# Five x places in the output projection, earlier norm loads, and second-batch value weights in the FFN places

### What does this kernel compute?

```python
h = rms_norm(x, norm1_g)
cb, cc, cv, fq, fk, fv, xq, ga, gb, gc, ff = split_cols(h @ w_in)
y_conv = cb * (causal_conv3(cc * cv) + conv_b)
y_fox = forgetting_attention(rms_norm(fq), rms_norm(fk), fv, log_sigmoid(ff + bias))   # 8 heads of 128
y_xa = memory_cross_attention(rms_norm(xq), rms_norm(mem) @ w_mem_kv)                  # 4 heads of 256
merged = (sigmoid(ga) * (y_conv @ w_br_conv) + sigmoid(gb) * (y_fox @ w_br_fox)
          + sigmoid(gc) * (y_xa @ w_br_xa))
x = x + merged @ w_o
gu = rms_norm(x, norm2_g) @ w_ffn_in
x = x + (silu(gu[..., :D_FF]) * gu[..., D_FF:]) @ w_ffn_out
```

### What does the change do?

Three parts. In the output projection x has five places: the three there were, and `Q0` and `Q1`, which hold the memory branch's keys and values until its last matmul, and later the FFN's residual tiles. The first five x tiles of a batch are asked for ahead of the last merge (about 110 us of matmuls) instead of at the projection's first tiles; tile t + 5 is asked for behind the norm multiply (`xn`) of tile t. The first norm and the memory norm ask for their x two tiles ahead of the norm. The second batch's value weights may take a "Z" place as well as a "B" place.

```diff
 def order_norm1(b):
     for t in range(NT):
-        out.append([("xload", ("1", b, t))] + norm_front(("1", b, t))
+        loads_ = range(3) if t == 0 else range(t + 2, min(t + 3, NT))
+        out.append([("xload", ("1", b, n)) for n in loads_] + norm_front(("1", b, t))
                    + (norm_back(("1", b, t - 1)) if t else []))
...
 def order_mem(b):
-    out = [[("xload", ("m", b, 0))] + norm_front(("m", b, 0)),
-           [("xload", ("m", b, 1))] + norm_front(("m", b, 1)) + norm_back(("m", b, 0)),
+    out = [[("xload", ("m", b, 0)), ("xload", ("m", b, 1))], norm_front(("m", b, 0)),
+           norm_front(("m", b, 1)) + norm_back(("m", b, 0)),
            norm_back(("m", b, 1))]
...
 def order_wo(b):
-    out = [[("xload", ("2", b, 0)), ("xload", ("2", b, 1))] + mms(0) + mms(1) + sums(0)]
+    out = [mms(0) + mms(1) + sums(0)]
     for t in range(NT):
         chunk = []
         if t + 2 < NT:
-            chunk += [("xload", ("2", b, t + 2))] + mms(t + 2)
+            chunk += mms(t + 2)
         if t + 1 < NT:
             chunk += sums(t + 1)
         chunk.append(("xn", ("2", b, t)))
+        if t + 5 < NT:
+            chunk.append(("xload", ("2", b, t + 5)))
...
-        chunks += order_xa(b) + order_merge(b, "xa")
+        chunks += order_xa(b) + [[("xload", ("2", b, t)) for t in range(5)]] + order_merge(b, "xa")
...
-        allowed = (W_PLACES[1] if what in ("k", "q") else W_PLACES[0] + W_PLACES[2] if what in ("fg", "fu", "fo")
-                   else W_PLACES[0])
+        allowed = (W_PLACES[1] if what in ("k", "q") else W_PLACES[0] + W_PLACES[2]
+                   if what in ("fg", "fu", "fo") or what == "v" and b else W_PLACES[0])
...
         elif kind == "xload":
-            take(step, "xt", next_of("xt", (0, 1, 2)), ("x1st", k[1:]) if k[0] == "2" else ("xn", k))
+            if k[0] == "2":
+                take(step, "xt", next_of("xt5", range(5)), ("x1st", k[1:]))
+            else:
+                take(step, "xt", next_of("xt3", range(3)), ("xn", k))
...
+        xts += [Q0[:].bitcast(F32), Q1[:].bitcast(F32)]
...
                 if kind == "xload":
+                    if s >= 3:
+                        e.wait_ge(*at("xpv", (b, 3, 3, 1)))
...
                 elif kind == "yload":
-                    e.wait_ge(*at("xpv", (b, 3, 3, 1)))
+                    for t in range(NT - 5, NT):
+                        s_of, stored = xt_value[("x1st", (b, t))]
+                        if s_of >= 3:
+                            e.wait_ge(*at("xn", ("2", b, t)))
+                            e.wait_ge(s_x[s_of], stored)
```

More of the change, by code:

```diff
@@ L500, in build_program @@
     xt_value, yt_value = {}, {}
-    xt_count, yt_count = [0] * 3, [0] * 4
+    xt_count, yt_count = [0] * 5, [0] * 4
     for step in steps:
@@ L529, in build_program @@
         s_w = {p: semaphore(f"dw{p[0]}{p[1]}") for ps_ in W_PLACES for p in ps_}
-        s_x = [semaphore(f"dx{i}") for i in range(3)]
+        s_x = [semaphore(f"dx{i}") for i in range(5)]
         s_y = [semaphore(f"dy{i}") for i in range(4)]
@@ L549, in build_program @@
         W = sb("W", [128, 6 * 2048], BF16)
-        xts = [sb(f"xt{i}", [128, D], F32) for i in range(3)]
+        xts = [sb(f"xt{i}", [128, D], F32)[:] for i in range(3)]
         gt = sb("gt", [128, D], F32)
@@ L678, in sync_program @@
                         e.wait_ge(*at("xn", ("2",) + free[1]))
-                    nc.sync.dma_start(out=xts[s][:], in_=src).then_inc(s_x[s], 16)
+                    if s >= 3:
+                        e.wait_ge(*at("xpv", (b, 3, 3, 1)))
+                    nc.sync.dma_start(out=xts[s], in_=src).then_inc(s_x[s], 16)
                 elif kind == "x1st":
@@ L684, in sync_program @@
                     nc.sync.dma_start(out=out_d[b * S + t * 128:b * S + (t + 1) * 128, :],
-                                      in_=xts[s][:]).then_inc(s_x[s], 16)
+                                      in_=xts[s]).then_inc(s_x[s], 16)
                 elif kind == "yload":
@@ L704, in sync_program @@
                         s_y[s], 16)
-            for s in range(3):
+            for s in range(5):
                 e.wait_ge(s_x[s], xt_count[s])
@@ L950, in scalar_program @@
                         e.wait_ge(*at("tap0", (k[1], 7, 3)))
-                    act(out=junk, in_=xts[s][:], func=AF.Square, accum_out=st[:, 2:3]).then_inc(sem["nsq"], 1)
+                    act(out=junk, in_=xts[s], func=AF.Square, accum_out=st[:, 2:3]).then_inc(sem["nsq"], 1)
                 elif kind == "nln":
@@ L1078, in vector_program @@
                         e.wait_ge(s_x[s], value)
-                    nc.vector.scalar_tensor_tensor(out=xnbs[place[step]][:], in0=xts[s][:],
+                    nc.vector.scalar_tensor_tensor(out=xnbs[place[step]][:], in0=xts[s],
                                                    scalar=slot_of_norm(k)[:, 1:2], in1=gt[:],
```

### What does the profiler show before the change?

One profiled execution on the slowest core, in us unless ns is written; L12 is line 12 of the kernel. 1 busy time (PEld: TensorE's weight loads), 2 busy tenths in 40 slices (PEclk: granted clock), 3 DMA queues, 4 the chain that ended last, 5 costly groups with the idle time before them and its releaser, 6 DMA issues.

```text
span 3170.5 us, 46500 instructions; the slowest of 8 cores (3149.4 to 3170.5 us)
## 1 busy us (share of the span) xinstructions
PE 2969.9 (94%) x16258; PEld 1440.1 (45%) x16258; DVE 1022.6 (32%) x1721; ACT 1293.6 (41%) x2214; POOL 222.6 (7%) x269
## 2 busy tenths in 40 slices
PE   6998999999999899989989999899999998999999
PEld 3454545444444444434434445454444443444444
DVE  3334444223344322122213444442233443221121
ACT  5666666323451333044205666662234513330110
POOL 0000000001000001011000000000010000010110
PEclk9999999999999999999989999999999999999999
DMA  8422201336413877786553121003364127676943
GB/s 171 61 21 28 21 8 14 34 45 84 48 18 41 180 119 117 144 152 123 108 95 41 22 27 21 11 11 34 43 85 48 19 41 180 120 116 135 126 71 105
DMA packets 271536, 228.82 MB, mean 72 GB/s; under 512 B 9258, under 2 KB 241360, under 8 KB 271312
## 3 DMA queue, kind: packets, MB, share of 16 engines
q0 software_dynamic: 236688, 136.35, 36.5%
q1 hardware_dynamic: 33696, 89.14, 8.7%
q10 hardware_dynamic: 928, 0.35, 0.1%
HBM read 328.59 MB, written 33.55 MB: 114 GB/s over the span
## 4 chain that ended last, share of the span: by engine, by line
PE 87%; DMA 5%; DVE 3%; issue 2%; ACT 2%; DVEq 0%; POOL 0%; SPq 0%; ACTq 0%; POOLq 0%
PE bank L820 69%; PE bank_tr L820 6%; PE bank L890 4%; PE bank L873 3%; PE bank L733 3%; DMA xt<-x 2%; DMA W<-w_in 1%; DVE R L1156 1%; DMA out<-xt 1%; DMA W<-w_ffn_out 1%; PE bank_tr L840 1%; PE bank_tr L733 1%; PE bank L898 0%; DVE tmp L1236 0%; ACT pb L1016 0%
## 5 line engine op out<-in xcount | busy, mean ns | idle before, releaser
L820 PE MATMUL bank<-R,W 128*128 128x512 bf16 x4424 | 1045.6, 380 | 12.0 <-ACT tmp L1056 11.2
L820 PEld LDWEIGHTS bank<-R,W 128*128 128x128 bf16 x4424 | 428.8, 98 | 503.6 <-issue 16.6
L1016 ACT ACTIVATE pb<-bank,bias_all 128x512 bf16<-128x512 f32 (+3 forms) x640 | 387.8, 623 | 283.8 <-PE bank L877 143.0
L820 PE MATMUL bank<-VYC,W 128*128 128x512 bf16 (+1 forms) x1600 | 363.5, 371 | 0.0
L820 PE MATMUL bank<-R,VYC 128*128 128x512 bf16 x1472 | 332.1, 381 | 3.0 <-ACT tmp L1056 3.0
L1022 ACT ACTIVATE tmp<-bank 128x512 f32<-128x512 f32 x192 | 114.7, 597 | 460.1 <-PE bank L820 459.9
L1056 ACT ACTIVATE tmp<-bank 128x512 f32<-128x512 f32 x176 | 104.7, 597 | 459.1 <-PE bank L820 458.8
L820 PE MATMUL bank<-W,R 128*128 128x512 bf16 x1024 | 244.0, 394 | 46.3 <-DMA W<-w_in 23.6
L890 PE MATMUL bank<-VYC,pb 128*128 128x129 bf16 x2176 | 229.7, 221 | 51.0 <-DVE tmp L1171 37.0
L1269 DVE TENSOR_TENSOR VYC<-bank,tmp 128x512 bf16<-128x512 f32 x176 | 121.7, 691 | 479.7 <-PE bank L820 395.6
L890 PEld LDWEIGHTS bank<-VYC,pb 128*128 128x128 bf16 x2176 | 171.6, 98 | 188.8 <-issue 70.5
(11 more groups left out here) (117 smaller groups left out, 2613.2 us busy)
## 6 DMA issues: line engine op xcount, KB each, us to landing
xt<-x SPq DMA_DIRECT2D x64, 512.0 KB, 7.1
W<-w_in POOLq DMA_DIRECT2D x64, 512.0 KB, 10.0
VYC<-w_ffn_in POOLq DMA_DIRECT2D x46, 512.0 KB, 13.3
W<-w_ffn_in POOLq DMA_DIRECT2D x42, 512.0 KB, 10.9
out<-xt SPq DMA_DIRECT2D x32, 512.0 KB, 6.9
Q<-out SPq DMA_DIRECT2D x64, 256.0 KB, 3.4
out<-Q SPq DMA_DIRECT2D x64, 256.0 KB, 3.4
W<-w_ffn_out POOLq DMA_DIRECT2D x22, 512.0 KB, 8.2
```

Source lines behind the costliest of these rows:

```text
L820: m = nc.tensor.matmul(out, lhsT=l, rhs=r, start=(i == 0), stop=(i == len(pairs) - 1))
L1016: act(out=pbs[place[step]][:, c0:512], in_=bank[place[("qk", k)]][:, c0:512], func=AF.Exp, scale=SCALE_FOX, bias=bias_all[:, i, h:h + 1]). ...
```

### How long did it take before?

| | |
|---|---|
| time, median of 3 | 3171.57 us (3171.54 to 3283.37) |
| the profiled execution | 3172.04 us |
| its span on the slowest core | 3170.5 us (eight cores: 3149.4 to 3170.5) |
| mean granted TensorE clock of that core | 0.987 |
| PE busy | 2969.9 us (94%) |
| ScalarE, VectorE busy | 1293.6 us (41%), 1022.6 us (32%) |
| chain that ended last: PE, DMA, VectorE, ScalarE | 87%, 5%, 3%, 2% |

### Faster or slower?

Faster: a run takes 1.5% less time than it did.

The changed kernel takes 3127.86 us (3127.73 to 3128.13) against 3171.57 us for the kernel before: a ratio of 0.9852, 95% interval 0.9818 to 0.9886, so about 1.5% faster. Measured once more, on the chip of the last experiment, it took 3128.50 us, ratio 0.9846 (0.9827 to 0.9866). In some executions of every kernel the cores of a die run slower at a lower clock (3590.05 us is such a time of the changed kernel), and every time and ratio in this and the later sections is taken without them (3127.99 and 3174.97 us are the medians with them).

A forecast was written before the change was run, and what follows sets the result against it. TensorE was taken to bound the kernel, busy through 94% of the span. Gains of 20 us (output projections), 9 (FFN input) and 17 (second batch's start) sum to 46, giving 3123 us, between 3104 and 3143.

The forecast's parts named there:

- The parts are separate and add up: Whole kernel: gains of 20, 9 and 17 us sum to 46 us; small waits may add a few.
- The output projections give 20 of 25 us: Both output projections: 13.3 and 12.1 us lost to idle and clock; five places with x landed beforehand return 20.
- is asked for only when an earlier sum has been stored: Output projection, three places: x loads wait for stores, a store, load, store, load chain at 8.36 and 9.48 us.
- SyncE still waits for a store in its queue: Output projections after the change: a store still waits ahead of the next, so 20 of 25 us are counted.
- The turn gives 9 us: FFN input: x load sits behind FFN stores; asked two tiles ahead it has landed, saving 9 us.
- The step between the batches gives 17 us: Second batch's start: value weights get places freed earlier; of 14.4 us idle and 3.8 clock, 17 go.
- Nothing at the kernel's start: Kernel's start: SyncE already ran ahead of the norms, so nothing changes.
- The counter-case: Merge: five x loads, 2.5 MB, delay its weights; new waits of about 28 us per batch, 3182 us; no chance given.

The follow-up runs named there:

- the last experiment: Changed kernel with five x places in the output projection, but x asked for as before, two tiles ahead: 3148.88 us, ratio to the kernel before 0.9904.
- the last measurement: The changed kernel as it is, measured again as yardstick beside the run with five places asked late: 3128.50 us; the kernel before took 3179.31 us there.

### Why was the prediction right, and where it was off?

The change made the kernel 1.5% faster, 3127.86 us against 3171.57, because TensorE's waits for transfers went away in four stretches: about 10 and 13 us in the two output projections, 11 us at the turn from FFN output to FFN input, and 12 us at the step into the second batch, on the slowest cores (44.3 us between the spans of 3170.5 and 3126.2 us). The prediction, 3123 us with 3104 to 3143, named the four stretches and the sum, 46 us.

- *The parts are separate and add up: right by stretch, nearly so by time.* With the value weights put back alone the kernel took 3139.72 us, with the norm loads put back alone 3138.65, with the old projection alone 3142.80; each lost its own stretch and no other. The three losses make 37.6 us of the 43.7 us that the whole change gave (50.8 us on the chip of the last measurement); where the rest is stays open.
- *The output projections give 20 of 25 us: right in size (23.2 us on the slowest cores, 21.2 on middle ones), and right in its step, which was not the whole.* The prediction said that a tile's x "is asked for only when an earlier sum has been stored". The kernel before's slowest core runs so: store, load, add, store, load, 19.5 us for three tiles, for which TensorE needs 11.7. The prediction left out two things. The load also waits for the norm multiply of the place's former tile, and on some cores that comes last: load, add, norm multiply, load, 13.4 us for two tiles on core 4 of the kernel before, for which TensorE needs 7.8. Both waits come from the number of places: with three places and x asked for ahead of the merge the projections took 289.3 and 288.1 us, nearly as before the change (290.3 and 289.9). And the request's position in SyncE's list closes a loop of its own: with five places and the request two tiles ahead, behind an earlier tile's store, load and add take 11.3 us for two tiles, and the projections took 290.9 and 290.2 us. Only both together opened it (280.8 and 278.1 us), since a request five tiles ahead is then bound to an add four tiles before it, and four tiles are 15.6 us of matmuls. With five places, what the first five requests ahead of the merge give and what the distance of five in the loop gives was not measured apart. The DMA page of the Trainium skill ("DMA: Bandwidth & Descriptors", "Anatomy of one DMA") has it that a semaphore wait of a DMA is done by the sequencer that issues it, ahead of dispatch. The trace agrees: with five places and the late request, each load left 0.4 to 0.9 us behind a store that had waited for its sum.
- *"SyncE still waits for a store in its queue": right.* What is left in the first projection of the changed kernel (slowest core) is a chain of stores, each awaited before the next load:

```profile
1044.97 8.06 DMA out<-xt
...
1053.63 10.48 DMA out<-xt
...
1064.66 13.07 DMA out<-Q
...
1077.86 7.10 DMA Q<-x
```

  It costs PE (TensorE) little by now. Its waits there in the kernel before, from 1035 us to 1096, and after, from 1040 to 1110, as total us, times, longest:

```profile
PE bank L820 <- DVE xt L1259: 9.3, 4, 4.5
```

```profile
PE bank L835 <- DVE xt L1274: 1.9, 1, 1.9
PE bank L835 <- ACT R L984: 1.6, 1, 1.6
```

- *The turn gives 9 us: right,* 10.8 on the slowest cores and 14.0 on middle ones. The prediction counted one idle stretch of 7.0 us and its clock. On the slowest cores TensorE waited there three times for ScalarE's SiLU, 11.7 us in all, and now once, 2.5 us; with the norm loads put back alone the three waits are back (10.5 us). A part was lost again on the slowest core: PE waits 3.3 us there for a residual tile that SyncE loads behind eight stores.
- *The step between the batches gives 17 us: the mechanism right, the size 12.0 on the slowest cores.* The value weights had to wait for a place until the last FFN output matmul and landed 16.56 us later; with a place in the FFN part they are asked for some 40 us earlier. The 14.4 us wait of TensorE for them is gone whole, it is back (14.4 us) with the value weights put back alone, and middle cores gain 16.5 us (170.1 to 153.6). The slowest core of the changed kernel loses some of it just ahead, at the last FFN output weights: they land 7.17 us after their issue (4.97 on the slowest core of before), PE waits 3.5 us instead of 1.3, and the next 14 matmuls run at the lower clock (1.2 GHz: 0.43 us each, granted clock 0.52 in this stretch).

```profile
1555.31 5.96 PE L835 MATMUL bank<-W,VYC 128*128 128x512 bf16 x14 [3.53 <-DMA W<-w_ffn_out]
```

  Whether the value loads issued right behind it slow that transfer stays open: its median over eight cores is 5.3 us before, 5.5 after and 5.6 with the value weights put back, which speaks against it, but the two longest (7.17 and 7.10) are both the changed kernel's.
- *Nothing at the kernel's start: right.* The last merge of the first batch starts at 928.72 us against 927.64.
- *The counter-case, that five x loads hold up the weights of the last merge: did not come.* The 512 matmuls of the last merge take 110.52 us in both kernels, in both batches.

So the terms were right within 2 to 5 us each. That the sum came out so close on the slowest cores (46.1 us in the four stretches, 46 predicted) is in part luck: +3 us in the projections and +2 at the turn stood against -5 at the step between the batches. A middle core gained 51.7 us in the four stretches. The slowest core decides the time: the median core's span fell by 50.0 us (3165.6 to 3115.6), the slowest one's by 44.3.

### What carries over to other kernels?

A prefetch needs two distances that are as long as its turn: places to land in, and a position in the issuing engine's list ahead of the waits it would stand behind; either one alone gave 2 us or less of 10 to 12 a projection here. Before adding buffers, follow the repeating loop in the chain, count the tiles that pass per turn, and compare it with the matmuls of as many tiles. Do so on several cores: the slowest core alone showed one of the two waits that kept a place, the store or the norm multiply. Where a load waits for one consumer's last use at a stage boundary, look for places that were freed earlier in the stage: here that was worth 16.5 us on a middle core for one line.

### What did the runs show of the hardware?

A wait of 3.53 us in a stretch of full clock was followed by 14 matmuls in 5.96 us (0.43 us each, the lower level of 1.2 GHz); after a wait of 1.33 us at the same place in the kernel before, the same 14 took 3.18 us. So 2.2 us more of waiting cost 5.0 us.

The same 512 KB weight load, with the same list around it, took 4.37 to 7.17 us to land on the eight cores of one run. The slowest core had the longest of them. Its step between the batches was 3.6 us longer than a middle core's (157.2 against 153.6), and its turn 5.1 us longer (279.7 against 274.6). What makes one core's transfers slower than another's was not tested.
